# Repeated first-table experts taken from TensorE's products, second-table rows shared up to a level

### Which function is being tuned?

```python
def peer_ffn(xn, w_query, sub_keys_1, sub_keys_2, expert_u, expert_v):
    q = (xf @ w_query).reshape(t, PEER_HEADS, D_KEY)          # 8 heads
    s1 = einsum('thd,nd->thn', q1, sub_keys_1); s2 = ...      # 128 keys each
    ...                                                        # top 16 of the sums -> idx, sc
    gate = softmax(sc)
    u = take(expert_u, idx)                                    # rows of 2048 float32, first table
    act = gelu(einsum('td,thkd->thk', x, u))
    vv = take(expert_v, idx)                                   # second table
    return einsum('thk,thkd->td', gate * act, vv)
return rmsnorm(x + peer_ffn(rmsnorm(x)), norm_final_g)
```

### What was edited?

1. The first seven first-table tiles of pass 0 (`BY_TOKEN = 7`) are not multiplied by VectorE. TensorE turns each (sixteen 128 x 128 transposes to PSUM, copied back by ScalarE into the slot) and multiplies it by all 32 tokens, so the product of each of these 7 x 128 experts with every token is known.
2. A pick of pass 0 with rank 7 or more, or any pick of pass 1, whose expert stands among those (up to four distinct ones a partition) gets an index beyond the first table and is skipped. Its product is fetched by a 0/1 matrix on TensorE (`fetch`) and picked out on VectorE (`take_fetched`).
3. In pass 1 the swap with the partner goes up to a level (`take_up_to_level`) that counts the rows spared so far, and in pass 0 the partner is another one (`near`).
4. Small work moves: parts of `find_shares` 1 and 2 to GpSimd, the scaling by the shares to ScalarE; the sharers are counted with 16 columns in place of 512.

```diff
+BY_TOKEN = 7
+BY_ROW = TOPK - BY_TOKEN
...
             m = before - WEIGHT_TILES
-            if m < 2 * TOPK:
-                eng.wait_ge(dotted, m + 1)
+            if m < BY_TOKEN:
+                eng.wait_ge(multiplied, m + 1)
+            elif m < 2 * TOPK:
+                eng.wait_ge(dotted, m + 1 - BY_TOKEN)
...
                 for g in range(2):
                     for k in range(TOPK):
-                        if k % HALF == 0:
-                            pool.wait_ge(idx_ready, 2 * g + k // HALF + 1)
+                        if g == 1 and k in PLACED_BEFORE:
+                            place_shares(1 + PLACED_BEFORE.index(k))
+                        if g == 0 and k == 0:
+                            pool.wait_ge(idx_ready, 1)
+                        elif g == 0 and k == BY_TOKEN:
+                            pool.wait_ge(spared, 1)
+                        elif g == 1 and k == 0:
+                            spare_old()
...
+                def turn_quarter(i, j):
+
+                    done = 4 * i + j
+                    if done >= 2:
+                        pe.wait_ge(turn_copied, done - 1)
+                    u = ring[:, slot(u_tile(0, i)), :]
+                    for b in range(4):
+                        last = nc.tensor.transpose(ps[:, TURN_BANKS[j % 2], b * P:(b + 1) * P],
+                                                   u[:, (4 * j + b) * P:(4 * j + b + 1) * P], ident)
+                    last.then_inc(tile_turned, 1)
+
+                def multiply_quarter(i, j):
+
+                    pe.wait_ge(turn_copied, 4 * i + j + 1)
+                    u = ring[:, slot(u_tile(0, i)), :]
+                    for b in range(4):
+                        last = nc.tensor.matmul(ps[b * OWN:(b + 1) * OWN, TOKEN_BANK, i % 2 * P:(i % 2 + 1) * P],
+                                                xn2T[:, b, j * OWN:(j + 1) * OWN], u[:, (4 * j + b) * P:(4 * j + b + 1) * P],
+                                                start=j == 0, stop=j == 3, skip_group_check=True)
+                    if j == 3:
+                        last.then_inc(multiplied, 1)
...
                 pe.wait_ge(names_copied, 4)
                 pe.wait_ge(s_copied, 2)
+                multiply_tiles(0, 3)
                 for i in range(4):
                     name_quarter(1, i)
-
-                pe.wait_ge(names_copied, 5)
+                pe.wait_ge(names_copied, 8)
+                multiply_tiles(3, BY_TOKEN)
...
+                name_hosts(0, share_f[0])
+                pe.wait_ge(spared, 2)
+                name_hosts(1, old_f)
+                pe.wait_ge(known_copied, 1)
+                pe.wait_ge(products_read, 1)
+                fetch(0)
+                fetch(1)
...
                 query_turned(0)
                 choose(0)
+                even_gate(0)
...
-                choose_sides()
+                make_matrices()
                 find_shares(0)
+                spare_shared()
                 dve.wait_ge(rep_done, 1)
-                dot(0, 0)
                 query_turned(1)
                 choose(1)
-                for k in range(1, 6):
-                    dot(0, k)
-                find_shares(1)
...
+                dot(0, 7)
+                dot(0, 8)
+                find_old()
+                dot(0, 9)
+                dot(0, 10)
+                find_shares(1)
+                even_gate(1)
+                dot(0, 11)
+                find_shares(2)
+                for k in range(12, TOPK):
                     dot(0, k)
+                own_products()
+                take_fetched(0)
+                dot(1, 0)
+                take_fetched(1)
+                make_whole(0)
                 know_partners()
                 look_beyond(0)
-                for k in range(12, TOPK):
-                    dot(0, k)
-                dot(1, 0)
+                dot(1, 1)
                 weigh(0)
-                for k in range(1, 9):
+                for k in range(2, 9):
                     dot(1, k)
+                idle_so_far()
                 part_spread(0)
```

More of the change, by code:

```diff
@@ L95, in hybrid_layer @@
         g_ml = part("g_ml").rearrange("p (c h) -> p c h", h=NH)
+        turns = part("turns")
+        to_near, to_opposite, even_step = (turns[:, i:i + 1] for i in range(3))
         keys = part("keys").rearrange("p (s n) -> p s n", s=2)
@@ L120, in hybrid_layer @@
         SQ, MS, ROOT, INV, TMP, WARM, EPS_COL, TOKEN_AHEAD = (col(16 + i) for i in range(8))
-        SIDE = col(24)
+        IDLE, IDLE_THEN, COME, GONE, MINE, LEVEL, BOTH, SIGN = (col(24 + i) for i in range(8))
         area = x_nat[:, :, :].rearrange("p a d -> p (a d)")
@@ L151, in hybrid_layer, with spare @@
         going = G[:, 2 * BLOCK:3 * BLOCK].rearrange("p (k t) -> p k t", t=OWN)
+        by_token = swT[:, :, :]
+        known = x_own[:, 0:BY_TOKEN * OWN]
+        picks = g_ffn[:, :].rearrange("p (r m) -> p r m", m=P)
+        bits = [0]
+        def spare(words):
+            bits[0] += words
+            assert bits[0] <= T
+            return sw[:, bits[0] - words:bits[0]]
+        spared_by = [spare(TOPK) for _ in range(2)]
+        old_key, old_alone, fetched_dots = (spare(TOPK) for _ in range(3))
+        old_same = spare(SHARES * TOPK).rearrange("p (r k) -> p r k", k=TOPK)
+        fetched_by_share = spare(SHARES * TOPK).rearrange("p (r k) -> p r k", k=TOPK)
+        old_top = x_own[:, BY_TOKEN * OWN + 2 * P:BY_TOKEN * OWN + 2 * P + HALF]
+        fetched_later = x_own[:, BY_TOKEN * OWN + 2 * P + HALF:BY_TOKEN * OWN + 2 * P + HALF + TOPK]
+        old_share, fetched = (spare(SHARES) for _ in range(2))
+        old_f = spare(3 * SHARES).rearrange("p (i r) -> p i r", r=SHARES)
+        columns, own_index_of_partition = [spare(SHARES) for _ in range(2)], spare(1)
+        apart = area[:, 0:SHARES * BY_TOKEN * OWN].rearrange("p (r n) -> p r n", r=SHARES)
+        near, apart_engines = (x_own[:, MATRICES_AT + i * P:MATRICES_AT + (i + 1) * P] for i in range(2))
         per_share = lambda: after_window(SHARES * TOPK).rearrange("p (r k) -> p r k", k=TOPK)
@@ L158, in hybrid_layer @@
                                     [per_share() for _ in range(3)])
+        to_spot, later_share, share_spare = [per_share() for _ in range(2)], four(1), four(2)
+        shares = (share, later_share, share)
         turned = sxT[:, :, :].rearrange("p k m -> p (k m)")
         named = (turned, work[:, D - TOPK:2 * D - TOPK])
+        old_table = turned[:, 0:BY_TOKEN * P + TOPK]
         own_names, named_or_own = work[:, 2 * D - TOPK:2 * D], work[:, D - TOPK:2 * D]
@@ L289, in _, with pool_chain, split_keys @@
                           allow_small_or_imprecise_dtypes=True).then_inc(spots_known, 1)
+                def pool_chain(instruction):
+                    pool_step_at[0] += 1
+                    instruction.then_inc(pool_step, 1)
+                    pool.wait_ge(pool_step, pool_step_at[0])
+                pool_step_at = [0]
+                def split_keys(keys, share, same, places):
+                    for r in range(SHARES):
+                        nc.gpsimd.tensor_scalar(same[:, r, :], keys, share[:, r:r + 1], None, ALU.is_equal)
+                    ahead, whole = share_spare[:, 0, :], share_spare[:, 1, :]
+                    pool_chain(nc.gpsimd.tensor_scalar(ahead, share, 1.0 / P, -(P - 1) / (2.0 * P), ALU.mult, ALU.add))
+                    pool_chain(nc.gpsimd.tensor_scalar(ahead, ahead, TO_WHOLE, None, ALU.add))
+                    pool_chain(nc.gpsimd.tensor_scalar(places[:, 0, :], ahead, TO_WHOLE, -1.0, ALU.subtract, ALU.mult))
+                    pool_chain(nc.gpsimd.tensor_scalar(whole, places[:, 0, :], -float(P), None, ALU.mult))
+                    nc.gpsimd.tensor_tensor(places[:, 1, :], whole, share, ALU.subtract)
+                    return nc.gpsimd.tensor_scalar(places[:, 2, :], places[:, 0, :], float(OWN), TOKEN_AHEAD,
+                                                   ALU.mult, ALU.subtract)
@@ L477, in name_quarter @@
                         pe.wait_ge(names_copied, 1)
+                    if g == 1 and i >= 2:
+                        pe.wait_ge(names_copied, 4 + i - 1)
                     for k in range(4):
@@ new lines, in by_row, with multiply_tiles @@
+                def by_row(i):
+                    pe.wait_ge(token_copied, i + 1)
+                    nc.tensor.matmul(ps[:, PRODUCT_BANK, i * OWN:(i + 1) * OWN], by_token[:, i % 2, :], same_token[:, 0:OWN],
+                                     start=True, stop=True).then_inc(product_done, 1)
+                def multiply_tiles(first, end):
+                    for i in range(first, end):
+                        wait_landed(pe, u_tile(0, i))
+                        if i >= 2:
+                            pe.wait_ge(token_copied, i - 1)
+                        for j in range(4):
+                            turn_quarter(i, j)
+                            if j == 1 and i > first:
+                                by_row(i - 1)
+                            if j:
```

(103 more changed lines are left out.)

184 lines of the change are left out of this document (140 added, 44 removed).

### Where does the old version spend its time?

The page is one execution under the profiler, slowest core; times in us unless marked ns, Lnnn a source line. Parts: engine busy times, 40 slices in busy tenths (PEclk is TensorE's granted clock), DMA queues, the critical chain, the costliest instruction groups (busy, mean ns, idle before and its releaser), DMA issues.

```text
span 464.4 us, 4873 instructions; the slowest of 8 cores (461.6 to 464.4 us)
## 1 busy us (share of the span) xinstructions
PE 283.6 (61%) x1740; PEld 118.9 (26%) x1740; DVE 156.9 (34%) x339; ACT 57.7 (12%) x98; POOL 68.2 (15%) x76
## 2 busy tenths in 40 slices
PE   0499879656956566557547657324305476698674
PEld 0396344111822122101013225123102122132011
DVE  0323111000401000000020074779999899940001
ACT  3421210000001000200000003006022150001000
POOL 2100000000000000000000012334413243457100
PEclk9999899999975655565657567557655597979657
DMA  7999999999999999999999999999999999999991
GB/s 215 334 339 346 337 339 346 343 308 338 344 345 341 350 347 316 334 339 346 344 344 342 344 310 339 339 341 335 349 343 343 320 342 329 337 339 341 335 316 64
DMA packets 22639, 152.13 MB, mean 328 GB/s; under 512 B 3768, under 2 KB 4024, under 8 KB 4156
## 3 DMA queue, kind: packets, MB, share of 16 engines
q1 hardware_dynamic: 13104, 94.51, 60.2%
q0 software_dynamic: 9216, 56.86, 36.2%
q10 hardware_dynamic: 296, 0.45, 0.4%
HBM read 161.80 MB, written 0.26 MB: 349 GB/s over the span
## 4 chain that ended last, share of the span: by engine, by line
SPq 34%; DMA 23%; issue 14%; DVE 13%; PE 12%; ACT 1%; DVEq 1%; POOL 0%; POOLq 0%; ACTq 0%
SPq L261 34%; DMA ring<-weights 15%; DMA ring<-expert_v,v_idx 6%; DVE xnT L925 5%; PE ps L362 3%; DVE x_nat L933 3%; DMA x_nat<-x_window 2%; PE ps L327 2%; PE ps L577 2%; PE ps L352 1%; PE ps L479 1%; PE ps L525 1%; ACT x_nat L601 0%; PE ps L342 0%; PE ps L369 0%
## 5 line engine op out<-in xcount | busy, mean ns | idle before, releaser
L327 PE MATMUL ps<-ring,xnT 128*32 128x256 f32 (+1 forms) x512 | 67.3, 552 | 32.2 <-DMA ring<-weights 32.2
L925 DVE SCALAR_TENSOR_TENSOR xnT<-ring,ps 128x2048 f32<-128x2048 f32 x32 | 71.3, 2283 | 0.2 <-DVE x_nat L916 0.2
L299 POOL DMA_INDIRECT ring<-expert_u,idx x32 | 30.2, 943 | 208.7 <-DVE idx L885 151.7
L577 PE MATMUL ps<-ring,x_nat 128*32 128x512 f32 x256 | 40.8, 750 | 16.1 <-DMA ring<-expert_v,v_idx 15.1
L327 PEld LDWEIGHTS ps<-ring,xnT 128*32 128x32 f32 (+1 forms) x512 | 23.9, 139 | 75.3 <-issue 72.6
L455 PE MATMUL ps<-ring,mixT 128*32 128x512 f32 x128 | 29.1, 996 | 19.5 <-DMA ring<-weights 17.9
L308 POOL DMA_INDIRECT ring<-expert_v,v_idx x32 | 32.4, 1013 | 35.8 <-DVE xnT L925 22.7
L327 PE MATMUL ps<-ring,work 128*32 128x256 f32 x256 | 24.0, 521 | 15.0 <-DMA ring<-weights 15.0
L533 PE MATMUL ps<-work,rows 128*128 128x512 f32 x8 | 6.6, 1004 | 23.4 <-DVE x_nat L969 23.4
L577 PEld LDWEIGHTS ps<-ring,x_nat 128*32 128x32 f32 x256 | 7.6, 119 | 47.8 <-issue 47.7
L479 PE MATMUL ps<-ident_twice,x_nat 128*128 128x128 f32 x64 | 11.4, 356 | 11.4 <-DVE idx L885 11.4
(11 more groups left out here) (249 smaller groups left out, 284.9 us busy)
## 6 DMA issues: line engine op xcount, KB each, us to landing
ring<-weights SPq DMA_DIRECT2D x88, 1024.0 KB, 33.5
x_nat<-x_window SPq DMA_DIRECT2D x2, 1024.0 KB, 9.8
ring<-expert_u,idx POOLq DMA_INDIRECT x32, 18.8
ring<-expert_v,v_idx POOLq DMA_INDIRECT x32, 17.7
smalls<-small ACTq DMA_DIRECT2D x1, 297.5 KB, 8.4
out<-work SPq DMA_DIRECT2D x1, 128.0 KB, 1.7
out<-work ACTq DMA_DIRECT2D x1, 128.0 KB, 1.8
sxT<-gains ACTq DMA_DIRECT2D x1, 18.0 KB
```

Of the source, the lines that this page charges most:

```text
L299: pool.indirect_dma_start(ring[:, slot(n), :], None, expert_u, bass.IndirectOffsetOnAxis(ap=idx[:, g, k:k + 1], axis=0))\
L327: last = nc.tensor.matmul(ps[g * rows_of:(g + 1) * rows_of, bank, 0:width], lhs(k, g), w[:, kk * 1024 + g * width:kk * 1024 + (g + 1) * wi ...
L577: last = nc.tensor.matmul(ps[b * OWN:(b + 1) * OWN, 4, :], spread[:, g, k, :], v[:, b * BLOCK:(b + 1) * BLOCK], start=False, stop=g == 1 a ...
L925: nc.vector.scalar_tensor_tensor(out=products[k % 2], in0=u, scalar=1.0, in1=x_rep, op0=ALU.mult, op1=ALU.mult, accum_out=dots[:, g, k:k + ...
```

### What were the times without the change?

| | |
|---|---|
| median of 3 runs | 465.94 us (465.44 to 467.33) |
| profiled execution, span of the slowest core | 464.4 us (cores 461.6 to 464.4) |
| PE busy | 283.6 us, 61% |
| DVE busy | 156.9 us, 34% |
| ACT busy | 57.7 us, 12% |
| POOL busy | 68.2 us, 15% |
| DMA | 152.13 MB, mean 328 GB/s |

### Faster or slower?

The kernel now needs 4.3% more time.

The changed kernel takes 486.79 us (median of 5 runs, 485.93 to 486.88) beside 465.94 us: a ratio of 1.043, 95% interval 1.040 to 1.047. It is 21 us slower. In the profiled execution the eight cores span 472.3 to 485.1 us (before: 461.6 to 464.4 us), so every core lost, by 8 to 22 us.

The account below looks back on a forecast made before the run. The prediction took the DMA engines as the bound, with VectorE's chain as second limit. Spared rows were to save 13 us of transfers, about 9 us of it kept, giving 457 us, range 449 to 465 us.

Parts of the forecast that it names:

- VectorE's chain: Second limit after the DMA engines: the chain naming the last second-table rows, at 411 us before, about 405 us after.
- 7 us of small work: On VectorE: small operations that the change takes off it, 7 us by the forecast's own estimate.
- The strongest way to the slower side: TensorE at clock 0.50, 9 us a tile: seventh slot free at 373 us, transfers out near 353 us, 473 us total.
- the forecast of 345 to 352 us: On TensorE: turning and multiplying seven tiles, 5 to 7 us each from 300 us, ends at 345 to 352 us.
- 16 us of products: On VectorE: seven products of 2.28 us each that it no longer makes, 16 us.
- 13 us of small operations: On VectorE: small operations that the change adds, 13 us.
- 5 us of waiting for TensorE: On VectorE: waiting for the products from TensorE, some 5 us.
- The step that put the spared rows at 530 a core: In the gathers: repeats among 3,200 candidates, less some over the four-expert limit, spare 530 rows, 4.3 MB, 13 us of transfers.
- 18% of repeats: In the gathers: share of 3,200 candidates that repeat, estimated from the 30% of second-table rows already skipped.
- 9 of its 13 us: In the total time: of 13 us of transfers spared, about 9 us are kept, giving 457 us.
- That skipped rows cost no transfer time: On the DMA queues: both move bytes at about 338 GB/s with engines full until 450 us, so skipped rows cost none.
- That levelling the engines adds little: On the DMA engines: levelling adds little, as their mean share stays at 1.00 until just before the end.

### Why was the prediction wrong?

The forecast was 457 us, 2% faster; measured were 486.8 us, 4.3% slower by the ratio of the runs. The step that failed is VectorE's chain: the forecast had it wait some 5 us, for TensorE's products alone, and write the last second-table indices at about 405 us. They came at 433.9 us on the slowest core, because of a wait of 20.4 us for GpSimd that the forecast put at nothing.

**The main cause: a wait of VectorE for GpSimd that was not seen.** The forecast booked 7 us of small work saved on VectorE, much of which the change moves to GpSimd, as a saving without a price. But VectorE may not start the search of the next list before GpSimd has done the first job, and GpSimd's program has that job behind eleven gathers, two of which wait for ring slots that TensorE is still multiplying. By the program the search uses nothing of the job; it waits only because it writes over `key` and `top_key`, which the job still has to read. By the same reading a second pair of these would take the wait out too; no run tried it. VectorE stands idle for 20.4 us on the slowest core and for 14.3 to 22.0 us on the eight. So the indices of the first second-table pass came late as well (its first gather left at 393.4 us, before at 368.6 us), and the DMA engines lost 12.5 us at 380 to 400 us. With the same jobs placed ahead of the sixth and eighth gather in place of the twelfth and thirteenth, the wait on the slowest core was 5.3 us and the ratio to the kernel before fell from 1.043 to 1.015; with the jobs back on VectorE it fell to 1.009. Measured beside these two, a kernel that kept the long wait, and skipped no first-table row, stood at 1.040. The Trainium skill, page PSUM — Partial Sum Buffer, section Engine vs sequencer instructions, says that the "queues are strict FIFO" on GpSimd, as on ScalarE and VectorE. The trace agrees: the job was ready to run at 333.1 us and started at 352.6 us, 0.02 us after the eleventh gather.

**The strongest way to the slower side** was named as a slow TensorE, at a granted clock of 0.50, that frees the seventh slot at 373 us. That is not what happened. The clock was 1.00 at 310 to 330 us, a tile took 4.7 us (transposes of 0.27 us; of the 0.23 to 0.36 us that the forecast took from the rows before, only the 0.36 stands in them), and the slot came free at 346.6 us, inside the forecast of 345 to 352 us. The place was right, the seven slots, and the harm went another way: not through transfers that run out, but through a small job queued behind the gathers that wait for the slots.

**VectorE's chain otherwise.** The forecast took 16 us of products and 7 us of small work off it, added 13 us of small operations and 5 us of waiting for TensorE. On the slowest core the stretch from the last expert index of pass 1 to the last second-table indices grew from 99.5 us (310.43 to 409.92 us, the slowest core before) to 122.4 us (311.34 to 433.72 us). Four waits make 28.8 us of that: 3.2 us for the first tile that VectorE multiplies, the 20.4 us for GpSimd, and 3.7 and 1.5 us for TensorE. The last two are the 5 us of the forecast. The work without the four did fall, by about 6 us and not 10. The fetch of the products is the dear part: with the list jobs on VectorE, leaving the fetch out made the time from the first gather to the first second-table gather of pass 1 (mean of eight cores) 8.1 us shorter, and the ratio to the kernel before fell from 1.009 to 0.994.

**The bytes.** The step that put the spared rows at 530 a core, 13 us of transfers, was mis-sized: 1.56 to 1.97 MB were spared, 190 to 240 rows, 5 us. Of its 3,200 candidates 6 to 8% were skipped and not 17%. Why is open: the forecast gives no working for its 18% of repeats, and no run looks at it. The forecast kept 9 of its 13 us, also without a working. Of the 5 us none was kept: with every first-table row gathered again the kernel takes the same time within its interval (1.040 beside 1.043), and with the wait removed as well the skipping brought no gain (1.005 without it, 1.009 with it).

**That skipped rows cost no transfer time** was right as far as the traces tell: the gathers move 54.72 MB in 34.5% of the span of 485.1 us, 327 GB/s, a little under the 340 GB/s of the weight queue in the same run (94.51 MB in 57.3%). The skipping is not what makes the difference: with every first-table row gathered, and the wait left in, it was 332 GB/s (56.34 MB in 34.8% of 488.2 us).

**The level.** That levelling the engines adds little was right: with the list jobs on VectorE and strict turns in place of the level in pass 1, the ratio was 1.003, with the level 1.009.

So the loss of 4.3% is, by the runs, 2.9 to 3.4 points of waiting for GpSimd, and about 1 point of a chain that the fetch makes longer by more than the skipped bytes and the lighter products give back.

### What carries over to other kernels?

Work moved to an engine that issues gathers is not free work: ask which instruction stands ahead of it in that engine's program, what that one waits for, and who waits for the job, be it for its result or only for a buffer that it still reads. Here two numbers in a tuple, the places of two small jobs among sixteen gathers, were worth 13 us.

Fewer bytes do not help a kernel whose DMA engines are full, if the indices of the next transfers come from a chain that has only a few microseconds to spare; by the forecast's own estimate the last indices came only 8 us before the queued work ran out, and a saving in bytes eats that margin first.

### What was not expected of the hardware?

The same list job takes GpSimd and VectorE different times. From the clamp of the four keys to the places of the shares it took VectorE 1.7 us (295.8 to 297.5 us, first list) and GpSimd 4.1 us (352.6 to 356.7 us, second list), 2.4 times as long. Most of that is a longer sequence for the same result: four comparisons (1.20 us) in place of one (0.22 us), roundings in place of shifts. Operation by operation the gap is smaller: the clamp of 128x4 numbers took 0.17 us on VectorE and 0.28 us on GpSimd, and from its start to the start of the comparison that needs it 0.28 and 0.45 us. The Trainium skill, GPSIMD Engine Reference, section Key points, has VectorE at about twice GpSimd's speed in elementwise work. This pair, of a few numbers a partition, comes out at 1.6 times.

The eight cores, within 3 us of each other before, lie 13 us apart after the change. The wait of 14.3 to 22.0 us goes with it: cores 5 to 7, which wait 14 to 16 us, span 472 to 477 us, and cores 0 to 3, which wait 20 to 22 us, span 480 to 485 us. Why the slots come free later on some cores was not followed up.
